# Expert weights of a mixture of experts loaded in 16 KB runs, with transposes that read at a matching step

## The chip, the cores and the metric

The kernel runs on one core of a Trainium2 chip. The metric is the device time of one execution in microseconds (us); less is better. All data is 32-bit float.

## What is computed

One step of a hybrid decoder layer for 288 tokens (256 of a prompt, 32 of running samples): attention and a state-space branch, cross-attention over a memory, and last a mixture of experts. Only the last part is touched by the change. Cut to what matters:

```python
D_MODEL = D_FF = 1024; N_EXPERTS = 32; TOP_K = 4

def moe_ffn(h, w_router, b_router, w_gate_up, b_gate_up, w_down, b_down):
    top_val, top_idx = lax.top_k(tok @ w_router + b_router, TOP_K)
    top_w = softmax(top_val)
    ...
    def expert_block(xe, e):                         # rows routed to expert e
        gu = xe @ w_gate_up[e] + b_gate_up[e]        # (1024, 2048)
        g = minimum(gu[:, 0::2], 7.0)
        u = clip(gu[:, 1::2], -7.0, 7.0)
        act = (u + 1.0) * (g * sigmoid(1.702 * g))
        return act @ w_down[e] + b_down[e]           # (1024, 1024)
    # each token adds the outputs of its 4 experts, weighted by top_w
```

The weights of one expert are 8 MB (w_gate_up) and 4 MB (w_down). They are stored row by row: a row of w_gate_up is 8 KB, a row of w_down 4 KB, and the row is the dimension over which the matmul sums.

## The kernel before

The program is hand-scheduled: each engine has its own list of instructions, and semaphores tie them together. The part before the mixture of experts takes about the first 450 us. Then a loop over the 32 experts runs on TensorE (`expert`, L893 to L955), VectorE (L1459 to L1500), ScalarE (L1781 to L1799) and SyncE, which issues the loads of the weights (`load_expert`, L1980 to L1988, and `next_expert`, L2017). Up to 64 token rows are handled for each expert; the two halves of a row of 1024 values stand in partitions 0 to 63 and 64 to 127, so tiles such as XG (gathered rows) and AC (activations) are 128 x 512.

The weights of an expert come in six loads of 2 MB. Loads 0 to 3 are w_gate_up, 256 rows each; loads 4 and 5 are w_down, 512 rows each. Each goes to its own slot of a ring of six in SBUF; load 0 alternates between slot 0 and a spare tile in the arena, which is why lines of the profile name `ring` or `arena` as the target. A slot is loaded for the next expert when TensorE has used it (`unit_used`). SyncE takes the loads in the order 0 to 5 and waits in that order.

In one load, row t*128 + p goes to partition p as its t-th row (t = 0, 1 for w_gate_up, t = 0 to 3 for w_down). TensorE multiplies chunk k of the sum (128 rows) with `w[:, k % 2, ...]` or `w[:, k % 4, ...]`, so the activations must be turned so that partition p of chunk k holds the value for that same row. That is what the transposes do.

For one expert TensorE runs, in this order:

- gate and up (L907): 8 chunks of 4 matmuls against XT, with the bias of the down projection (L917) after the second chunk, and the scatter of the previous expert's rows (L887) after the second, fourth and sixth
- the gather of the next expert's rows (L869) and half of its biases (L837), while VectorE and ScalarE compute the activations from PSUM (L1484, L1485, L1791, L1487, L1489)
- four transposes of AC (L932), copied to AT by ScalarE (L1794), and the other half of the biases (L837) beside that copy
- the first half of the down projection (L943), three transposes of the selection matrix (L952), four transposes of XG (L878 in `turn_gathered`), copied to XT by ScalarE (L1779), and the second half of the down projection (L943)

A transpose is a matmul with the data as the stationary operand, which a weight load (PEld) reads from SBUF, and an identity matrix as the moving one. In the profile a weight load and a matmul have one record each for a transpose; an ordinary 32-bit matmul has two of each.

Of the kernel before, what the change touches and what calls it, by code (L numbers as in the profile page):

```python
# [22 lines left out]
P = 128  # L23
D = 1024
# [12 lines left out]
NE, FF = 32, 1024  # L37
# [106 lines left out]
def build(nc, a, o):  # L144
# [4 lines left out]
    with ExitStack() as ctx:  # L149
# [5 lines left out]
        def sem(name):  # L155
            if name not in sems:
                sems[name] = ctx.enter_context(nc.semaphore(name))
            return sems[name]
# [14 lines left out]
        PS = ctx.enter_context(nc.psum_tensor("PS", [P, 8, 512], F32))  # L173
# [33 lines left out]
        def slot(name, *dims):  # L207
            v = ring[:, (U[name] if isinstance(name, str) else name) % RING, 0:int(np.prod(dims))]
            if len(dims) == 1:
                return v  # L210
            names = "abcde"[:len(dims)]
            return v.rearrange("p (" + " ".join(names) + ") -> p " + " ".join(names),
                               **{names[i]: dims[i] for i in range(len(dims))})

        ident = cst("ident")
# [60 lines left out]
        XG = ar(13736, 512)  # L276
# [11 lines left out]
        AC = ar(12384, 512)  # L288
        SPARE = ar(14640, 2, 2 * FF)
# [36 lines left out]
        def _(pe):  # L326
# [22 lines left out]
            for m in range(8):  # L349
                last = nc.tensor.transpose(PS[:, 5, m * 24:(m + 1) * 24], SC[0:24, m * P:(m + 1) * P],  # L350
                                           ident[0:24, 0:24])
# [4 lines left out]
            for g, name in enumerate("qkvz"):  # L356
                loaded(name)
                w = slot(name, KT, 512)
                for t in range(2):
                    if 2 * g + t == 5:  # L360
                        pe.wait_ge(sem("conv_state_kept"), 1)
                    for k in range(KT):
                        last = mm(PS[:, 2 * g + t, :], hT[:, k, t * P:(t + 1) * P], w[:, k, :],  # L363
                                  start=k == 0, stop=k == KT - 1)
# [3 lines left out]
            for k in range(KT):  # L368
                for g, name in enumerate("qkvz"):
                    last = mm(PS[32 * g:32 * g + 32, 0, :], hT[:, k, SEQ:NTOK], slot(name, KT, 512)[:, k, :],  # L370
                              start=k == 0, stop=k == KT - 1, tile_position=(0, 32 * g))
# [4 lines left out]
            for t in range(3):  # L376
                for k in range(KT):
                    last = mm(PS[0:ROWS[t], 1, t * 8:t * 8 + 8], hT[:, k, COL0[t]:COL0[t] + ROWS[t]], WDT[:, k, :],
                              start=k == 0, stop=k == KT - 1)
            last.then_inc(sem("dt_raw_ready"), 1)  # L380

            for m in range(8):
# [6 lines left out]
                for k in range(KT):  # L389
                    last = mm(PS[:, bank, 0:NTOK], w[:, k, m % 4 * P:(m % 4 + 1) * P], hT[:, k, :],  # L390
                              start=k == 0, stop=k == KT - 1)
# [3 lines left out]
            for t in range(2):  # L395
                pe.wait_ge(sem("qk_normed"), t + 1)
                pe.wait_ge(sem("xbc_kept"), 16)
                for j in range(2):
                    for p in range(4):
                        last = nc.tensor.transpose(PS[:, 2 * t + j, p * P:(p + 1) * P],  # L400
                                                   QK[:, t, j, 2 * p:2 * p + 2, :].rearrange("p h d -> p (h d)"),
                                                   ident)
                    last.then_inc(sem("qk_turned"), 1)
            pe.wait_ge(sem("qk_normed"), 3)
            for j in range(2):
                r = slice(32 * j, 32 * j + 32)
                for p in range(4):
                    last = nc.tensor.transpose(PS[:, 4 + j, p * NTS:(p + 1) * NTS],
                                               QKS[r, 2 * p:2 * p + 2, :].rearrange("p h d -> p (h d)"),
                                               ident[r, r])  # L410
# [4 lines left out]
            for m in range(8):  # L415
                last = nc.tensor.transpose(PS[0:27, 6 + m // 4, m % 4 * P:(m % 4 + 1) * P], TAIL[:, m, :], ident)
# [5 lines left out]
            for i in range(2):  # L422
                for b in range(4):
                    for c in range(2):
                        p, e = 2 * (b // 2) + c, b % 2
                        nk = (i + 1) * P
                        last = mm(PS[:, 4 * (1 - i) + b, c * 256:c * 256 + nk],
                                  qT[64 * e:64 * e + 64, p, i * P:(i + 1) * P], kT[64 * e:64 * e + 64, p, 0:nk],
                                  start=True, stop=True)
# [3 lines left out]
            for t in range(3):  # L433
                pe.wait_ge(sem("conv_silu_ready"), 8 if t < 2 else 16)
                pe.wait_ge(sem("scores_kept"), 1 if t < 2 else 2)
                if t == 2:
# [3 lines left out]
                    for c in range(3):  # L440
                        n = ROWS[c]
# [3 lines left out]
                        last = mm(PS[0:n, 1, CUM + 32 + c * 8:CUM + 40 + c * 8], tot, DTA[0:n, c, :], start=True, stop=True)  # L445
# [428 lines left out]
            def turn_gathered(n):  # L874

                pe.wait_ge(sem("xg_kept"), n + 1)
                for c in range(4):
                    last = nc.tensor.transpose(PS[:, 2, c * P:(c + 1) * P], XG[:, c * P:(c + 1) * P], ident)  # L878
                last.then_inc(sem("xg_turned"), 1)

            def scatter(n, t, banks=(6, 7)):
# [9 lines left out]
            def expert(it, q, pair, odd):  # L891
# [36 lines left out]
                pe.wait_ge(sem("expert_steps"), 3 * it + 1)  # L928
                gate_up_biases(it + 1, 0)
                pe.wait_ge(sem("act_ready"), it + 2)  # L930
                for c in range(4):
                    last = nc.tensor.transpose(PS[:, 4, c * P:(c + 1) * P], AC[:, c * P:(c + 1) * P], ident)  # L932
                last.then_inc(sem("act_turned"), 1)
                gate_up_biases(it + 1, 1)

# [964 lines left out]
        def _(sp):  # L1900
# [73 lines left out]
                    sp.dma_start(WR[:, :, :], a["w_router"][0].rearrange("(k p) n -> p k n", p=P)  # L1974
                                 ).then_inc(sem("router_loaded"), 16)

            gu = a["w_gate_up"][0].rearrange("e (j t p) n -> e j p t n", p=P, t=2)
            dn = a["w_down"][0].rearrange("e (j t p) n -> e j p t n", p=P, t=4)

            def load_expert(j, e, odd):  # L1980
                src = gu[e, j] if j < 4 else dn[e, j - 4]
                dst = slot(j, 2, 2 * FF) if j < 4 else slot(j, 4, D)
                loaded = f"slot{j}_loaded"
                if j == 0 and odd:
                    dst, loaded = SPARE, "spare_loaded"
                if not isinstance(e, int):
                    src = (gu[bass.ds(e, 1), j] if j < 4 else dn[bass.ds(e, 1), j - 4]).rearrange("a p t n -> (a p) t n")
                sp.dma_start(dst, src).then_inc(sem(loaded), 16)  # L1988


# [101 lines left out]
```

## Time and profile before

| | us |
|---|---|
| time, three runs | 1505.53, 1505.78, 1508.53 |
| median | 1505.78 |
| span of the profiled execution | 1499.6 |
| TensorE (PE) busy | 1416.6 (94%) |
| its weight loads (PEld) | 542.2 (36%) |
| VectorE (DVE) busy | 414.1 (28%) |
| ScalarE (ACT) busy | 279.0 (19%) |
| loaded and stored by DMA | 470.19 MB, mean 314 GB/s |

The median lies 6.2 us above the span of the profiled execution, which begins with its first instruction. The profile counts matmuls as busy from their start to a modelled end, so a full TensorE row says that the engine was never left without work, and not that it ran at its peak. "Clock" is the TensorE clock that was granted, as a share of the full 2.4 GHz; the lower level of 1.2 GHz shows as 0.5. "DMA share" is the mean busy share of the 16 DMA engines.

### The profile page before, as it was taken

The page shows a single profiled execution, that of the slowest core. Times are in us where ns is not written, and L with a number is a line of the kernel's source. Part 1 is how long each engine was busy: PE and PEld are TensorE (multiplying, and loading weights), DVE is VectorE, ACT ScalarE, POOL GpSimd, SP SyncE. Part 2 cuts the span into 40 slices and gives each one's busy share as a digit, 9 for nine tenths or more (in the row PEclk, how much of TensorE's full clock was granted, in tenths as well). Part 3 has the DMA queues.
Part 4 walks back from the last instruction along what each step waited for, and adds up shares of the span by engine and source line. Part 5 has one row for each costly group of instructions (what it writes and reads, how often), then busy time and mean ns, then how long its engine had stood idle before and what let it go on. Part 6 is the DMA issues. An engine that isn't in the chain of part 4 may idle for free.

```text
span 1499.6 us, 16322 instructions
## 1 busy us (share of the span) xinstructions
PE 1416.6 (94%) x6562; PEld 542.2 (36%) x6562; DVE 414.1 (28%) x663; ACT 279.0 (19%) x519; POOL 34.2 (2%) x42
## 2 busy tenths in 40 slices
PE   7997788997788999999999999999999999999998
PEld 3476444344442333333333333333333333333332
DVE  1347720134042222223222222222222222222223
ACT  2135233113321111111111111111111111111110
POOL 0012400000000000000000000000000000000000
PEclk9998778998987999999999999999999999999999
DMA  9151078742183999999999999999999999999992
GB/s 346 72 194 39 1 259 338 255 174 90 56 336 143 368 382 394 377 394 397 399 389 385 400 399 401 391 387 397 397 401 400 381 395 390 382 395 384 382 390 85
DMA packets 95533, 470.19 MB, mean 314 GB/s; under 512 B 6401, under 2 KB 6657, under 8 KB 60660
## 3 DMA queue, kind: packets, MB, share of 16 engines
q1 hardware_dynamic: 93812, 463.69, 78.8%
q0 software_dynamic: 1696, 6.14, 1.3%
q8 instruction: 18, 0.29, 0.1%
q14 instruction: 7, 0.06, 0.0%
HBM read 463.94 MB, written 5.88 MB: 313 GB/s over the span
## 4 chain that ended last, share of the span: by engine, by line
PE 90%; DVE 5%; ACT 4%; issue 1%; DMA 0%; SPq 0%; DVEq 0%; ACTq 0%
PE PS L907 30%; PE PS L943 16%; PE PS L887 7%; PE PS L869 6%; PE PS L837 4%; PE PS L363 4%; PE PS L663 3%; PE PS L390 2%; PE PS L917 2%; PE PS L705 2%; PE PS L878 1%; PE PS L623 1%; PE PS L932 1%; PE PS L952 1%; PE PS L717 1%; ACT arena L1681 1%
## 5 line engine op out<-in xcount | busy, mean ns | idle before, releaser
L907 PE MATMUL PS<-ring,arena 128*64 128x512 f32 x1792 | 410.7, 600 | 0.8 <-ACT arena L1779 0.8
L1463 DVE TENSOR_TENSOR X<-X,PS 128x1024 f32<-128x1024 f32 (+1 forms) x99 | 120.3, 1217 | 695.9 <-PE PS L887 695.9
L943 PE MATMUL PS<-ring,arena 128*64 128x512 f32 x1024 | 241.6, 615 | 0.0
L907 PEld LDWEIGHTS PS<-ring,arena 128*64 128x64 f32 x1792 | 120.6, 137 | 276.1 <-issue 276.1
L1791 ACT ACTIVATE arena<-arena 128x512 f32<-128x512 f32 x32 | 20.1, 629 | 553.9 <-DVE arena L1484 553.9
L943 PEld LDWEIGHTS PS<-ring,arena 128*64 128x64 f32 x1024 | 69.7, 140 | 147.4 <-issue 120.9
L887 PE MATMUL PS<-arena 64*128 64x512 f32 x396 | 111.2, 640 | 0.9 <-ACT arena L1799 0.9
L869 PE MATMUL PS<-arena 128*64 128x512 f32 (+1 forms) x396 | 98.1, 613 | 2.9 <-issue 2.9
L837 PE MATMUL PS<-arena 32*64 32x512 f32 x264 | 71.3, 618 | 0.0
L887 PEld LDWEIGHTS PS<-arena 64*128 64x128 f32 x396 | 30.0, 184 | 80.6 <-issue 80.6
L907 PE MATMUL PS<-arena 128*64 128x512 f32 x256 | 57.6, 592 | 0.0
L363 PE MATMUL PS<-ring,arena 128*128 128x512 f32 x128 | 55.2, 593 | 0.5 <-DVE arena L1026 0.5
L869 PEld LDWEIGHTS PS<-arena 128*64 128x64 f32 (+1 forms) x396 | 25.6, 137 | 68.4 <-issue 68.4
L1484 DVE TENSOR_SCALAR arena<-PS 128x512 f32<-128x512 f32 x32 | 22.1, 691 | 76.0 <-PE PS L907 76.0
L663 PE MATMUL PS<-ring,mixT 128*128 128x512 f32 x96 | 41.7, 594 | 0.0
L1796 ACT COPY arena<-PS 128x288 f32<-128x288 f32 x32 | 12.8, 400 | 153.8 <-PE PS L952 153.8
L1791 ACT ACT_TABLE_LOAD x32 | 41.1, 1283 | 0.6
L1799 ACT COPY arena<-PS 128x512 f32<-128x512 f32 x32 | 18.7, 585 | 96.3 <-PE PS L943 96.3
L363 PEld LDWEIGHTS PS<-ring,arena 128*128 128x128 f32 x128 | 24.2, 190 | 30.7 <-issue 30.1
L917 PE MATMUL PS<-arena 32*64 32x512 f32 x128 | 34.4, 613 | 0.0
L390 PE MATMUL PS<-arena,ring 128*128 128x288 f32 x128 | 33.0, 422 | 0.0
L907 PEld LDWEIGHTS PS<-arena 128*64 128x64 f32 x256 | 18.4, 137 | 36.5 <-issue 36.5
(323 smaller groups left out, 1083.4 us busy)
## 6 DMA issues: line engine op xcount, KB each, us to landing
ring<-in_w_gate_up SPq DMA_DIRECT2D x112, 2048.0 KB, 11.8
ring<-in_w_down SPq DMA_DIRECT2D x64, 2048.0 KB, 10.0
arena<-in_w_gate_up SPq DMA_DIRECT2D x16, 2048.0 KB, 15.0
ring<-in_w_in SPq DMA_DIRECT2D x6, 2048.0 KB, 17.2
ring<-in_cache_win_k SPq DMA_DIRECT2D x8, 1024.0 KB, 7.1
ring<-in_cache_win_v SPq DMA_DIRECT2D x8, 1024.0 KB, 10.8
ring<-in_w_out SPq DMA_DIRECT2D x2, 2048.0 KB, 13.8
ring<-in_cache_mem_k SPq DMA_DIRECT2D x4, 1024.0 KB, 7.7
```

The costliest lines, as they stand in the source:

```text
L363: last = mm(PS[:, 2 * g + t, :], hT[:, k, t * P:(t + 1) * P], w[:, k, :], start=k == 0, stop=k == KT - 1)
L390: last = mm(PS[:, bank, 0:NTOK], w[:, k, m % 4 * P:(m % 4 + 1) * P], hT[:, k, :], start=k == 0, stop=k == KT - 1)
L663: last = mm(PS[:, 2 * t + half, :], lhs[:, k, t * P:(t + 1) * P], w(k), start=k == 0, stop=k == nk - 1)
L705: last = mm(PS[:, MKV_BANKS[n], :], HMT[:, k, t * P:(t + 1) * P], w[:, k, :], start=k == 0, stop=k == KT - 1)
L837: mm(PS[64 * half:64 * half + 64, nb, :], EROW[0:NE, :], BGU[0:NE, c:c + 512], start=True, stop=False, tile_position=(0, 64 * half))
L869: last = mm(PS[64 * half:64 * half + 64, 2, :], SEL[0:m, t, :], XN[0:m, t, half * 512:(half + 1) * 512], start=t == 0, stop=t == 2, tile_p ...
L887: last = mm(PS[:, banks[half], :], SW[r, t * P:(t + 1) * P], YB[r, :], start=True, stop=True)
L907: last = mm(PS[64 * half:64 * half + 64, nb, :], XT[:, k, :], w[:, k % 2, c:c + 512], start=False, stop=k == KT - 1, tile_position=(0, 64 ...
L917: mm(PS[64 * half:64 * half + 64, 5, :], EROW[0:NE, :], BD[0:NE, half * 512:(half + 1) * 512], start=True, stop=False, tile_position=(0, 6 ...
L943: last = mm(PS[64 * half:64 * half + 64, 5, :], AT[:, k % 4, 64 * (k // 4):64 * (k // 4) + 64], w[:, k % 4, half * 512:(half + 1) * 512], ...
L1463: v.tensor_tensor(x, x, PS[0:n, b:b + 2, :], ALU.add).then_inc(sem("scatter_added"), 1)
L1791: s.activation(SG, G1, ACT.Sigmoid, scale=1.702).then_inc(sem("sigmoid_ready"), 1)
```

## The change

The rows of one load are spread over the partitions in another order: partition p takes the neighbouring rows 2p and 2p + 1 of w_gate_up (4p to 4p + 3 of w_down) instead of rows that are 128 apart. In memory these are 16 KB in one run, and both sides of the transfer are now written as one run of 16 KB in each partition. Chunk k of the sum now holds the rows with the same t, so the transposes read every second column of XG and every fourth column of AC. The loads are the same in number, size, order and target, and so are all instructions of the compute engines but for the steps of these two reads.

```diff
             def turn_gathered(n):
 
                 pe.wait_ge(sem("xg_kept"), n + 1)
+                xg = XG.rearrange("s (j p t) -> s j t p", p=P, t=2)
                 for c in range(4):
-                    last = nc.tensor.transpose(PS[:, 2, c * P:(c + 1) * P], XG[:, c * P:(c + 1) * P], ident)
+                    last = nc.tensor.transpose(PS[:, 2, c * P:(c + 1) * P], xg[:, c // 2, c % 2, :], ident)
                 last.then_inc(sem("xg_turned"), 1)
...
                 pe.wait_ge(sem("act_ready"), it + 2)
+                ac = AC.rearrange("s (p t) -> s t p", t=4)
                 for c in range(4):
-                    last = nc.tensor.transpose(PS[:, 4, c * P:(c + 1) * P], AC[:, c * P:(c + 1) * P], ident)
+                    last = nc.tensor.transpose(PS[:, 4, c * P:(c + 1) * P], ac[:, c, :], ident)
                 last.then_inc(sem("act_turned"), 1)
...
-            gu = a["w_gate_up"][0].rearrange("e (j t p) n -> e j p t n", p=P, t=2)
-            dn = a["w_down"][0].rearrange("e (j t p) n -> e j p t n", p=P, t=4)
+            gu = a["w_gate_up"][0].rearrange("e (j p t) n -> e j p t n", p=P, t=2)
+            dn = a["w_down"][0].rearrange("e (j p t) n -> e j p t n", p=P, t=4)
 
             def load_expert(j, e, odd):
                 src = gu[e, j] if j < 4 else dn[e, j - 4]
-                dst = slot(j, 2, 2 * FF) if j < 4 else slot(j, 4, D)
-                loaded = f"slot{j}_loaded"
-                if j == 0 and odd:
-                    dst, loaded = SPARE, "spare_loaded"
+                loaded = "spare_loaded" if j == 0 and odd else f"slot{j}_loaded"
                 if not isinstance(e, int):
                     src = (gu[bass.ds(e, 1), j] if j < 4 else dn[bass.ds(e, 1), j - 4]).rearrange("a p t n -> (a p) t n")
+                width = 2 * 2 * FF if j < 4 else 4 * D
+                dst = SPARE.rearrange("p t n -> p (t n)") if loaded == "spare_loaded" else slot(j, width)
+                src = src.rearrange("p t n -> p (t n)")
                 sp.dma_start(dst, src).then_inc(sem(loaded), 16)
```

## Rows read from the trace of the kernel before

**Rows 1.** The page: engines, the clock and the DMA engines over 40 slices.

```profile
PE 1416.6 (94%) x6562; PEld 542.2 (36%) x6562; DVE 414.1 (28%) x663; ACT 279.0 (19%) x519; POOL 34.2 (2%) x42
...
PEclk9998778998987999999999999999999999999999
DMA  9151078742183999999999999999999999999992
```

**Rows 2.** Windows: engine busy us (instructions), clock, DMA share, GB/s; most of the loop.

```profile
600.00:900.00 300.00, 300.00 (x1343) 93.36 (x1338) 74.34 (x103) 42.34 (x64) 0.00 (x0) 0.99 0.99 393
900.00:1200.00 300.00, 300.00 (x1354) 94.20 (x1352) 73.60 (x105) 45.38 (x70) 0.00 (x0) 1.00 0.99 394
```

**Rows 3.** Waits of SyncE's queue from 600 to 1400 us: total us, times, longest.

```profile
SPq L1988 <- PE PS L907: 396.0, 75, 7.8
SPq L1988 <- PE PS L943: 315.2, 50, 9.8
```

**Rows 4.** TensorE's timeline around one down projection: start, us, line, count.

```profile
930.44 1.45 PE L869 MATMUL PS<-arena 128*64 128x512 f32 x5
...
901.33 1.02 PE L837 MATMUL PS<-arena 32*64 32x512 f32 x4
902.28 0.66 PE L932 MATMUL PS<-CN,arena 128*128 128x128 f32 x4
902.87 1.07 PE L837 MATMUL PS<-arena 32*64 32x512 f32 x4
903.87 3.65 PE L943 MATMUL PS<-ring,arena 128*64 128x512 f32 x16
...
908.00 0.66 PE L878 MATMUL PS<-CN,arena 128*128 128x128 f32 x4
908.58 3.65 PE L943 MATMUL PS<-ring,arena 128*64 128x512 f32 x16
912.07 3.60 PE L907 MATMUL PS<-ring,arena 128*64 128x512 f32 x16
```

**Rows 5.** The timeline of SyncE's queue: loads of w_down, two per expert, from 875.86 us.

```profile
875.86 5.08 SPq L1988 DMA_DIRECT2D ring<-in_w_down  x2
...
907.70 5.08 SPq L1988 DMA_DIRECT2D ring<-in_w_down  x2
...
1226.05 5.08 SPq L1988 DMA_DIRECT2D ring<-in_w_down  x2
...
1259.54 5.08 SPq L1988 DMA_DIRECT2D ring<-in_w_down  x2
```

**Rows 6.** DMA view from 600 to 1400 us: loads, KB each, median us from issue to landing.

```profile
ring<-in_w_gate_up SPq DMA_DIRECT2D x88, 2048.0 KB, 11.9
ring<-in_w_down SPq DMA_DIRECT2D x50, 2048.0 KB, 10.0
arena<-in_w_gate_up SPq DMA_DIRECT2D x12, 2048.0 KB, 15.0
```

**Rows 7.** Windows inside one expert, columns as in Rows 2: loads back to back.

```profile
1236.20:1258.30 22.10, 22.10 (x92) 6.55 (x92) 7.80 (x11) 1.80 (x3) 0.00 (x0) 0.92 1.02 424
1258.30:1261.70 3.40, 3.40 (x19) 1.38 (x17) 0.00 (x0) 0.99 (x2) 0.00 (x0) 1.00 0.44 154
```

**Rows 8.** Instruction groups by form from 600 to 1400 us: count, busy us, mean ns, idle before.

```profile
L907 PEld LDWEIGHTS PS<-ring,arena 128*64 128x64 f32 x1379 | 92.5, 136 | 210.6 <-issue 210.6
L887 PEld LDWEIGHTS PS<-arena 64*128 64x128 f32 x300 | 22.6, 184 | 60.9 <-issue 60.9
L878 PEld LDWEIGHTS PS<-CN,arena 128*128 128x128 f32 x100 | 10.5, 140 | 1.0
L932 PEld LDWEIGHTS PS<-CN,arena 128*128 128x128 f32 x100 | 10.4, 140 | 20.3 <-DVE arena L1489 20.3
L932 PE MATMUL PS<-CN,arena 128*128 128x128 f32 x100 | 16.4, 286 | 0.0
```

**Rows 9.** Instruction groups of VectorE by form, whole span: operands read with a step or without.

```profile
L1487 DVE TENSOR_TENSOR arena<-arena 128x512 f32<-128x512 f32 x32 | 22.2, 693 | 3.1
L1484 DVE TENSOR_SCALAR arena<-PS 128x512 f32<-128x512 f32 x32 | 22.1, 691 | 76.0 <-PE PS L907 76.0
L1036 DVE TENSOR_REDUCE small<-arena 128x4 f32<-128x512 f32 x2 | 1.4, 686 | 0.1
L1434 DVE TENSOR_REDUCE arena<-arena 128x96 f32<-128x384 f32 x1 | 0.8, 801 | 0.0
```

**Rows 10.** Windows around one fall of the clock, columns as in Rows 2.

```profile
1251.80:1253.50 1.70, 1.70 (x10) 0.61 (x8) 1.40 (x4) 0.85 (x2) 0.00 (x0) 1.00 0.97 405
1253.50:1255.20 1.70, 1.70 (x6) 0.30 (x4) 0.00 (x0) 0.25 (x1) 0.00 (x0) 0.57 1.05 439
```

## The prediction

> **What bounds the kernel now.** I began with the page [rows 1]. From the 14th slice on, that is from some 490 us, TensorE and the DMA engines both stand at 9 tenths or more. So there are two candidates for the bound of the expert loop, and the change touches both: it makes the loads easier and perhaps the transposes harder. The windows [rows 2] confirm the tie: 393 and 394 GB/s with a DMA share of 0.99, and TensorE busy for 300.00 of 300 us. A share does not say who waits for whom, so I went to the waits next. From 600 to 1400 us SyncE's queue, which issues the loads, stood waiting for TensorE's L907 and L943 for 396.0 + 315.2 = 711 us of 800 [rows 3]. It waits because the slot is still being read. TensorE has no wait for a transfer in that list; in its timeline [rows 4] each group starts where the one before it ends, short of what is pipelined. The loads of w_down of neighbouring experts start at 875.86 and 907.70 us [rows 5], a period of 31.84 us, and it repeats to 0.01 us for nearly all experts. A loop that waited for memory would not be that even. TensorE is the bound; the DMA engines only look full.
>
> How near are they to being the bound? An expert is six loads of 2048 KB, 12.58 MB. In 31.84 us that is 395 GB/s. In a stretch where loads were queued back to back they moved 424 GB/s [rows 7], at which an expert takes 29.7 us. So the transfers have 31.84 - 29.7 = 2.1 us (7%) to spare for each expert. They also have slack in time: a slot is loaded again right after its last use and is used next a period later, less the 3.6 us for which a use lasts, so some 28 us ahead, while the loads land in a median of 10.0, 11.9 and 15.0 us [rows 6]. Some 13 us are left.
>
> **The change part by part.**
>
> *The loads.* Each of the 128 loads of w_gate_up goes from 256 runs of 8 KB to 128 of 16 KB, each of the 64 of w_down from 512 of 4 KB to 128 of 16 KB. That is 128 x 128 + 64 x 384 = 40960 runs fewer. Issue, order, waits and bytes stay. Whatever that gives is hidden: TensorE waits for no load, and SyncE would only wait longer for TensorE. I take a gain of 0. What hides it is the 28 us of lead, and it would take a load that lands 13 us later to uncover it. If a landing came 2 us sooner, nothing would use it, since a slot's next load starts with TensorE's last read. In the prologue the first expert's weights are asked for while TensorE is still in the memory attention, and the loop starts behind the routing, so nothing is gained there either. From below, a loss, if long runs were slower: that has its own case, below.
>
> *The transposes of AC (L932), every fourth column.* No row of the trace shows TensorE reading with a step, so I bound it. A transpose's weight load takes 140 ns and its matmul 286 ns on average [rows 8]. Four of them take 0.66 us together [rows 4], of which the last matmul is some 0.27: they follow one another at (0.66 - 0.27) / 3 = 0.13 us. The four loads are busy for 10.4 us / 25 = 0.42 us of that, so loads overlap each other and the matmuls. Low end: the step is free, 0. For: L1484 reads every second element of its operand in 691 ns and L1487 neighbouring ones in 693 ns [rows 9], though that is another engine and for L1484 PSUM. High end: L1434 reduces 384 elements that lie 32 apart in 801 ns. L1036 reduces 512 neighbouring ones in 686; scaled to 384, with 0.15 us taken as a fixed part (my guess at it), that is 0.15 + 0.536 x 384 / 512 = 0.55 us. The step costs 0.25 us for 384 elements, 0.65 ns for each. A weight load of 128 columns would take 83 ns more, four of them 0.33 us. Between them lies TensorE's own row: an ordinary load of 64 columns takes 136 ns and one of 128 columns 184 ns [rows 8], so 64 more ordinary columns cost 48 ns. If a column read at a step takes as much longer as this, a transposing load goes from 140 to about 190 ns. I take this value, because it is the same engine and port. How much of the 50 ns is exposed? The first load of the group has nothing of its group before it and cannot hide; the other three are loaded while the matmul before them runs (0.13 us apart, 286 ns long), so I count them as hidden. That is 0.05 us for each expert. All four exposed would be 0.20. The delay is in full on the path: ScalarE's copy L1794 and the down projection L943 come behind it, with 27 us of L943 and L907 behind those and no wait in which it could vanish.
>
> *The transposes of XG (L878), every second column.* The same four loads of 140 ns. L1484 is the nearest row in the size of the step, and it pays nothing, so I take 0; the high end is again 0.33 us. Behind them TensorE goes on with L943 at once [rows 4], and XT is needed only 3.5 us later, so only time on TensorE itself counts.
>
> At these two reads a rule of the Trainium skill speaks against the change. *SBUF — State Buffer*, "Door 1: The DMA port swizzle", says that SBUF has lines of 16 bytes and that full bandwidth needs two accesses or more in a line, each crossing to a new line paying a penalty. A step of two floats meets a line twice, a step of four floats once, so by it L878 is free and L932 pays. The page gives no size for the penalty; no row of this trace has a TensorE read that tests it.
>
> *Sum.* Span 1499.6 + 32 x 0.05 = 1501.2; with the 6.2 us between span and median, 1507.4 us.
>
> **The clock.** Five experts took about 33.5 us instead of 31.84: one from 1226.05 to 1259.54 [rows 5], where the granted clock fell to 0.57 in one window and stood at 1.00 in the window before [rows 10]. The fall is from 2.4 to 1.2 GHz and costs 33.49 - 31.84 = 1.65 us each time, some 8 us in all. What came before it was the stretch with L837, the transposes L932 and the waiting for the activations, which is the same in every expert, and most of them pass it without a fall. So another period, or a longer stretch of transposes, may bring falls or spare them. The three times before, 1505.53, 1505.78 and 1508.53, lie up to two falls apart. I leave the count at five and put one or two falls, 1.65 to 3.3 us, into the range on either side.
>
> **The rivals.**
>
> 1. *The step is paid in the open.* A transposing load then needs all its extra time on TensorE, for AC alone: 0.20 us for each expert by TensorE's own row, 0.33 by L1434's, so 6.4 to 10.6 us, 1512.2 to 1516.4 us. It decides from 0.1 us on, where 3 us are reached. For it: loads and matmuls of a transpose are short, and with a load stretched beyond the 0.13 us between them the load sets the pace. The line rule of the Trainium skill's page named above leads here. Against it: 286 ns of matmul to hide behind. Chance 0.19.
> 2. *More falls of the clock.* The mechanism above, with a period that meets the low stretch more often: two to five more falls, 3.3 to 8.3 us on top of 1505.8 to 1507.4, so 1509 to 1515.7 us. For it: five falls came in two groups, which looks like a beat that a small change of period shifts. Chance 0.11.
> 3. *Long runs are slower.* The loop then becomes bound by its loads once they move less than 395 GB/s. At 380 GB/s an expert takes 33.1 us, 1.27 us more, and 31 of them give 39 us: about 1545 us. Against it: shorter runs are not what limits the rate in rows 7, and 7% must be lost first. Chance 0.05.
> 4. *Faster.* Either falls of the clock go away (all five: 8.3 us, so 1497.5 us; two: 1502.5), or TensorE's reads suffer from the many short writes in a way that no wait shows. For the latter nothing speaks: where the DMA share was 0.44 [rows 7] TensorE went no faster. Chance 0.07.
> 5. *The change does not do what it says.* The queue cuts the runs back to pieces of the old size, and the step costs nothing: 1505.8 us. Chance 0.06.
>
> **How the numbers follow.** My forecast, a cost of 0 to 0.05 us per expert with about as many falls as before, has a chance of 0.52 and gives 1507.4 us. A measurement of this kernel can tell about 0.2%, 3.0 us, from no change, so "same" runs from 1502.8 to 1508.8. Of the forecast's 0.52 a fall or two more puts 0.05 above that and fewer falls put 0.03 below; 0.44 is same, and with case 5 same is 0.50. Slower is 0.05 + 0.19 + 0.11 + 0.05 = 0.40, faster 0.03 + 0.07 = 0.10. The range reaches from two falls fewer than now, 1502.5, to the high end of case 1 and a little of case 2 beside it, 1517. It leaves out case 3 and most of case 4, 0.05 + 0.06, and some 0.05 of cases 1 and 2 together.
>
> **What the changed kernel's profile would show.** The page should count some 54600 DMA packets instead of 95533; a count near the old one is case 5. The mean of L932's and L878's weight loads tells the price of the step: 140 ns means none, about 190 on L932 alone the value I took. The group of four at L932 should last 0.71 us instead of 0.66 if the first load is exposed, 0.86 or more in case 1. The distance between loads of w_down of neighbouring experts should be 31.84 to 31.90 us; 32.04 or more is case 1. The number of experts with 33.5 us counts the falls. SyncE should wait for L907 and L943 as long as before or longer, and the DMA share should drop from 0.99 towards 29.7 / 31.84 = 0.93 if runs get cheaper; waits of L907 or L943 for a load would be case 3. The prediction is wrong if TensorE was in truth paced by the loads: then its groups of 16 matmuls would get shorter than 3.65 us.

## The result: slower by 0.95%

| | before | after |
|---|---|---|
| median of 4 runs, us | 1506.19 | 1520.5 |
| lowest and highest | 1505.53, 1508.53 | 1517.3, 1525.58 |
| span of the profiled execution | 1499.6 | 1519.6 |

The ratio is 1.0095, with a 95% interval from 1.0078 to 1.0113. The forecast of 1507.4 us was too low, and 1520.5 lies 3.5 us above the range.

### The profile page after: what moved, and what is told of

Read it like the earlier page. It is cut to its first block, busy times and chain, and to the rows that moved or that the text cites. A ratio compares the mean times of both kernels' runs of the same rounds, so it can differ in the third digit from the quotient of the medians.

```text
span 1519.6 us, 16322 instructions
## 1 busy us (share of the span) xinstructions
PE 1435.0 (94%) x6562; PEld 554.8 (37%) x6562; DVE 415.9 (27%) x663; ACT 279.3 (18%) x519; POOL 34.2 (2%) x42
## 2 busy tenths in 40 slices
DMA packets 54573, 470.19 MB, mean 309 GB/s; under 512 B 6401, under 2 KB 6657, under 8 KB 27892
## 4 chain that ended last, share of the span: by engine, by line
PE 90%; DVE 5%; ACT 3%; issue 1%; DMA 0%; SPq 0%; DVEq 0%; ACTq 0%
PE PS L908 30%; PE PS L945 16%; PE PS L888 7%; PE PS L869 6%; PE PS L837 4%; PE PS L363 4%; PE PS L663 3%; PE PS L390 2%; PE PS L918 2%; PE PS L705 2%; PE PS L879 2%; PE PS L934 1%; PE PS L623 1%; PE PS L954 1%; PE PS L717 1%; ACT arena L1683 1%
## 5 line engine op out<-in xcount | busy, mean ns | idle before, releaser
L908 PE MATMUL PS<-ring,arena 128*64 128x512 f32 x1792 | 410.7, 600 | 0.8 <-ACT arena L1781 0.8
L945 PE MATMUL PS<-ring,arena 128*64 128x512 f32 x1024 | 251.7, 637 | 0.0
L837 PE MATMUL PS<-arena 32*64 32x512 f32 x264 | 71.3, 618 | 0.0
L908 PEld LDWEIGHTS PS<-arena 128*64 128x64 f32 x256 | 18.4, 137 | 36.5 <-issue 36.5
## 6 DMA issues: line engine op xcount, KB each, us to landing
ring<-in_w_gate_up SPq DMA_DIRECT2D x112, 2048.0 KB, 10.1
```

The costliest lines, as they stand in the source:

```text
L837: mm(PS[64 * half:64 * half + 64, nb, :], EROW[0:NE, :], BGU[0:NE, c:c + 512], start=True, stop=False, tile_position=(0, 64 * half))
L908: last = mm(PS[64 * half:64 * half + 64, nb, :], XT[:, k, :], w[:, k % 2, c:c + 512], start=False, stop=k == KT - 1, tile_position=(0, 64 ...
L945: last = mm(PS[64 * half:64 * half + 64, 5, :], AT[:, k % 4, 64 * (k // 4):64 * (k // 4) + 64], w[:, k % 4, half * 512:(half + 1) * 512], ...
```

## The profile after

The page of the changed kernel: engines, clock and DMA over 40 slices, and the DMA totals.

```profile
PE 1435.0 (94%) x6562; PEld 554.8 (37%) x6562; DVE 415.9 (27%) x663; ACT 279.3 (18%) x519; POOL 34.2 (2%) x42
...
PEclk9998778998988999999999999999999999999999
DMA  9151078742174999999899999999999999999991
...
DMA packets 54573, 470.19 MB, mean 309 GB/s; under 512 B 6401, under 2 KB 6657, under 8 KB 27892
```

That line for the kernel before:

```profile
DMA packets 95533, 470.19 MB, mean 314 GB/s; under 512 B 6401, under 2 KB 6657, under 8 KB 60660
```

The change did what it says: 54573 packets for the same bytes, just the 95533 - 40960 that the runs of 16 KB give. TensorE ran the same 6562 matmul records and was busy 18.4 us longer. The loads did become cheaper, and nobody was waiting for that. These are windows with the columns of rows 2, the waits of SyncE's queue from 600 to 1400 us, and the loads in the DMA view of the same stretch:

```profile
600.00:900.00 300.00, 300.00 (x1325) 95.12 (x1321) 72.13 (x101) 42.44 (x64) 0.00 (x0) 0.99 0.95 389
...
SPq L1990 <- PE PS L908: 399.9, 75, 7.9
SPq L1990 <- PE PS L945: 315.9, 48, 10.0
...
ring<-in_w_gate_up SPq DMA_DIRECT2D x87, 2048.0 KB, 10.2
ring<-in_w_down SPq DMA_DIRECT2D x48, 2048.0 KB, 8.1
```

The DMA share fell from 0.99 to 0.95 [rows 2], a load of w_gate_up lands in 10.2 us instead of 11.9 and one of w_down in 8.1 instead of 10.0 [rows 6]. SyncE waited for TensorE for 716 us of 800, before for 711 [rows 3]. So TensorE is the bound as before, and the loss must be on it. The groups of the two transposes, by form, from 600 to 1400 us (count, busy us, mean ns):

```profile
L879 PE MATMUL PS<-CN,arena 128*128 128x128 f32 x96 | 17.9, 309 | 0.0
L934 PE MATMUL PS<-CN,arena 128*128 128x128 f32 x96 | 17.9, 309 | 0.0
...
L879 PEld LDWEIGHTS PS<-CN,arena 128*128 128x128 f32 x96 | 13.4, 208 | 1.0
L934 PEld LDWEIGHTS PS<-CN,arena 128*128 128x128 f32 x96 | 13.4, 208 | 19.5 <-DVE arena L1491 19.5
```

L879 turns XG at a step of two, L934 turns AC at a step of four (L878 and L932 of before). Their weight loads take 208 ns instead of 140 [rows 8], at both steps. TensorE's timeline over one down projection shows what of that is exposed, and something more:

```profile
976.08 0.75 PE L934 MATMUL PS<-CN,arena 128*128 128x128 f32 x4
976.76 1.07 PE L837 MATMUL PS<-arena 32*64 32x512 f32 x4
977.76 5.35 PE L945 MATMUL PS<-ring,arena 128*64 128x512 f32 x16
...
983.59 0.75 PE L879 MATMUL PS<-CN,arena 128*128 128x128 f32 x4
984.26 3.65 PE L945 MATMUL PS<-ring,arena 128*64 128x512 f32 x16
```

Each group of four transposes takes 0.75 us instead of 0.66 [rows 4]. Where the 0.09 us arise is seen in the first load and the first two matmuls of such a group, before and then after (timelines of PEld and of PE, each narrowed to these instructions):

```profile
902.28 0.14 PEld L932 LDWEIGHTS PS<-CN,arena 128*128 128x128 f32 x1 [0.81 <-DVE arena L1489]
...
902.28 0.44 PE L932 MATMUL PS<-CN,arena 128*128 128x128 f32 x2
```

```profile
1009.79 0.20 PEld L934 LDWEIGHTS PS<-CN,arena 128*128 128x128 f32 x1 [0.81 <-DVE arena L1491]
...
1009.80 0.51 PE L934 MATMUL PS<-CN,arena 128*128 128x128 f32 x2
```

The first load takes 0.20 us instead of 0.14 and delays the second matmul by as much. In the single records of all 32 groups the median from the first matmul to the second is 223 ns instead of 164, and each of the three distances behind it is 11 ns longer (109, 109, 202 ns before; 120, 120, 213 after). So 0.06 us are the first load and 3 x 0.01 the other three.

The first half of the down projection took 5.35 us in the expert above where the second took 3.65. The clock had fallen: it stood at 1.00 ahead of that half and at 0.51 in it (columns as in rows 2).

```profile
976.00:977.70 1.70, 1.70 (x10) 0.75 (x8) 0.92 (x2) 0.59 (x1) 0.00 (x0) 1.00 0.96 405
977.80:981.10 3.30, 3.30 (x10) 0.95 (x10) 0.00 (x0) 0.00 (x0) 0.00 (x0) 0.51 0.96 412
```

How often that happens stands in SyncE's timeline, in the loads of w_down:

```profile
949.58 5.14 SPq L1990 DMA_DIRECT2D ring<-in_w_down  x2
...
983.29 5.13 SPq L1990 DMA_DIRECT2D ring<-in_w_down  x2
...
1015.31 5.14 SPq L1990 DMA_DIRECT2D ring<-in_w_down  x2
...
1047.33 5.14 SPq L1990 DMA_DIRECT2D ring<-in_w_down  x2
...
1079.35 5.14 SPq L1990 DMA_DIRECT2D ring<-in_w_down  x2
...
1113.05 5.13 SPq L1990 DMA_DIRECT2D ring<-in_w_down  x2
```

An expert without a fall takes 32.02 us (1015.31 to 1047.33), 0.18 more than the 31.84 of before [rows 5], which is the two times 0.09 of the transposes. Here it takes 33.71 and 33.70 us once in four experts. Of the 30 distances in the trace 10 are long, and the last expert has a fall that no distance shows; before it was 5 and none. A fall costs 33.70 - 32.02 = 1.68 us.

The two spans differ by 20.0 us. The transposes are 32 x 0.18 = 5.8 of that and six more falls 6 x 1.68 = 10.1. The other 4.0 lie ahead of the loop, in code that is the same. The first gather in the timelines of before, of after and of p1_permuted_copies (below):

```profile
452.54 5.58 PE L869 MATMUL PS<-arena 128*64 128x512 f32 x12 [2.94 <-issue]
```

```profile
456.51 5.58 PE L869 MATMUL PS<-arena 128*64 128x512 f32 x12 [2.93 <-issue]
```

```profile
459.59 5.09 PE L869 MATMUL PS<-arena 128*64 128x512 f32 x12 [2.90 <-issue]
```

p1 is not slower than before, and s1 and s2 (below), which have one half of the change each, start it at 460.07 and 452.70 us. So these 4 us look like what one profiled execution differs from the next, and not like the change. The profiled execution of before was also a quick one: in every other profiled execution the span is 2.0 us below the time, which puts this one at some 1501.6 us, under all four of the table. Between the medians lie 14.3 us and not 20.0; less the 5.8 of the transposes that leaves 8.5 us, or about five more falls by estimate, since the falls of those executions were not counted. Runs of one kernel differ by the start and by the number of falls: 23 runs of the kernel before, in the first series below, lay between 1501.24 and 1509.82 us, median 1507.35.

## Experiments

The theory behind the first series: the strided weight load and the falls it brings are the whole loss, and the loads have no part in it. The rival is that the long runs disturb TensorE's reads. The falls of the clock come as a second question: do they depend on the period of the loop, or on what stands ahead of the down projection?

| kernel | median us | ratio to before, 95% interval | period us | falls in 30 distances |
|---|---|---|---|---|
| s1_steps_only | 1523.79 | 1.0098 (1.008 to 1.0116) | 32.02 | 10 |
| s2_runs_only | 1505.69 | 0.9992 (0.9983 to 1.0001) | 31.84 | 7 |
| s3_ac_step | 1521.94 | 1.0114 (1.0089 to 1.0139) | 31.93 | 12 |
| s4_xg_step | 1514.43 | 1.0043 (1.0027 to 1.0059) | 31.93 | 8 |
| p1_permuted_copies | 1507.76 | 0.9994 (0.998 to 1.0009) | 31.84 | 5 |
| d2_two_more | 1523.08 | 1.0098 (1.0075 to 1.0121) | 32.06 | 9 |
| f1_bias_rows | 1494.4 | 0.9908 (0.9891 to 0.9926) | 31.69 | 0 |
| f2_bias_rows_permuted | 1492.7 | 0.9892 (0.9873 to 0.9912) | 31.69 | 0 |
| a1_change_bias_rows | 1498.83 | 0.9941 (0.9922 to 0.996) | 31.88 | 0 |
| f3_gather_rows | 1478.42 | 0.9814 (0.9796 to 0.9832) | 31.40 | 0 |
| m1_short_old_runs | 1427.31 | 0.9488 (0.9463 to 0.9514) | see below | see below |
| m2_short_long_runs | 1403.14 | 0.932 (0.9299 to 0.934) | see below | see below |

**The steps alone, and the runs alone.** s1 is the kernel before with the two `transpose` lines of the change. s2 is the changed kernel with the two `transpose` lines of before.

> The loads are those of before (runs of 8 and 4 KB); only the transposes of XG and AC read at a step of 2 and of 4, so the rows meet the wrong weights and the experts' outputs are other values; the work is the same. Theory A, the steps carry the whole loss, 0.18 us per expert plus more falls of the clock: period 32.02 us, weight loads of both groups 208 ns, 7 to 10 falls, 1514 to 1522 us. Theory B, the long runs carry it (their writes disturb TensorE's reads): weight loads at 140 ns, period 31.84 us, 1504 to 1509 us.

> The loads are those of the change (runs of 16 KB); the transposes read without a step as before, so the rows meet the wrong weights and the experts' outputs are other values; the work is the same. Theory A (steps): weight loads 140 ns, period 31.84 us, 3 to 6 falls, 1503 to 1509 us, and loads that land in 10.1 instead of 11.9 us change nothing. Theory B (runs): weight loads 208 ns, period 32.02 us, 1514 to 1522 us.

The group of L934's loads in s1 and of L932's in s2, from 600 to 1400 us:

```profile
L934 PEld LDWEIGHTS PS<-CN,arena 128*128 128x128 f32 x96 | 13.4, 208 | 19.5 <-DVE arena L1491 19.5
```

```profile
L932 PEld LDWEIGHTS PS<-CN,arena 128*128 128x128 f32 x100 | 10.4, 140 | 20.3 <-DVE arena L1489 20.3
```

s1 has the changed kernel's period and falls, with the old loads; s2 has the time of before, with the new ones (0.9992, interval to 1.0001). The loss is the steps. Theory B falls. One thing more is seen here: s2 had seven falls where before and p1 had five, at the same period. A count from one profiled execution is good to some two falls.

**One step at a time.** Each is the kernel before with one edit.

First s3, a step of four, then s4, a step of two:

```diff
+                ac = AC.rearrange("s (p t) -> s t p", t=4)
                 for c in range(4):
-                    last = nc.tensor.transpose(PS[:, 4, c * P:(c + 1) * P], AC[:, c * P:(c + 1) * P], ident)
+                    last = nc.tensor.transpose(PS[:, 4, c * P:(c + 1) * P], ac[:, c, :], ident)
```

```diff
+                xg = XG.rearrange("s (j p t) -> s j t p", p=P, t=2)
                 for c in range(4):
-                    last = nc.tensor.transpose(PS[:, 2, c * P:(c + 1) * P], XG[:, c * P:(c + 1) * P], ident)
+                    last = nc.tensor.transpose(PS[:, 2, c * P:(c + 1) * P], xg[:, c // 2, c % 2, :], ident)
```

> Loads of before; only the transposes of AC read at a step, of 4. The rows of the down projection meet the wrong weights, so outputs are other values. If the price is the same for both steps, as in the profile of the change: period 31.84 + 0.09 = 31.93 us, AC's weight loads 208 ns, XG's 140. By a rule of two accesses in a line of 16 bytes only AC would pay: then this run has the whole 0.18 us, 32.02 us. The falls of the clock: between 3 and 10, I cannot say better; time 1508 to 1520 us.

> Loads of before; only the transposes of XG read at a step, of 2. The rows of gate and up meet the wrong weights, so outputs are other values. Same price for both steps: period 31.93 us, XG's weight loads 208 ns. By the rule of two accesses in a line it is free: period 31.84 us and 1504 to 1509 us. Time with the same price: 1508 to 1520 us, depending on the falls of the clock. If a fall needs the longer stretch right ahead of L943's first half, this run has about five falls and run s3_ac_step more; if only the period matters, both have the same number, since their periods are equal.

The two groups of weight loads in s3 (first fence) and in s4:

```profile
L933 PEld LDWEIGHTS PS<-CN,arena 128*128 128x128 f32 x100 | 14.0, 209 | 20.3 <-DVE arena L1490 20.3
...
L878 PEld LDWEIGHTS PS<-CN,arena 128*128 128x128 f32 x96 | 10.0, 140 | 1.0
```

```profile
L879 PEld LDWEIGHTS PS<-CN,arena 128*128 128x128 f32 x96 | 13.3, 208 | 1.0
...
L933 PEld LDWEIGHTS PS<-CN,arena 128*128 128x128 f32 x100 | 10.5, 140 | 20.3 <-DVE arena L1490 20.3
```

A step of four costs 209 ns a load, a step of two 208; each adds 0.09 us to the period. The rule of the Trainium skill (*SBUF — State Buffer*, "Door 1: The DMA port swizzle") that full bandwidth needs two accesses or more in a line of 16 bytes would, as the prediction read it, make the step of two free. It is not, so for this read the measurement decides against that reading. The periods are equal, yet s3 had 12 falls and 1521.94 us, s4 had 8 and 1514.43, with intervals of the ratio that do not touch. The mean granted clock of the single executions agrees with the times: 0.943 to 0.953 in s3, 0.951 to 0.958 in s4. So the period is not all: 0.09 us more right ahead of the first half of the down projection brought more falls in these runs than 0.09 us more between its halves. I had expected about five falls for s4 in that case; it had eight, and of the 7.1 us between it and the median of before, 1507.35, the step explains 32 x 0.09 = 2.9.

**Is it the stride or the time?** d2 has no step, and repeats one transpose behind each group, that of XG and that of AC:

```diff
+                last = nc.tensor.transpose(PS[:, 2, 3 * P:4 * P], XG[:, 3 * P:4 * P], ident)
...
+                last = nc.tensor.transpose(PS[:, 4, 3 * P:4 * P], AC[:, 3 * P:4 * P], ident)
```

> The kernel before, with one repeated transpose (no step) behind each of the two groups, which writes the same values to the same place: a longer period with all weight loads at 140 ns. Expected 0.11 to 0.13 us for each, a period of 32.06 to 32.10 us, so 7 to 8 us by the period alone, 1513 to 1515 us at five falls. If the falls depend on the period and on the length of the stretch with transposes and not on strided reads, their number is another one than five here too, 7 to 12, and the time 1516 to 1526 us; if strided reads are what brings them, it stays near five to seven.

Two more ordinary transposes cost 0.22 us for each expert and brought nine falls. A longer stretch of transposes, and with it a longer period, does that by itself; the strided read is only one way to get there.

**The new order of rows without strided reads by TensorE.** p1 takes the 16 KB runs and lets the copies that run anyway put the columns in place.

```diff
-                s.copy(XG, PS[:, 2, :]).then_inc(sem("xg_kept"), 1)
+                s.copy(XG.rearrange("s (j t p) -> s j t p", j=2, t=2),
+                       PS[:, 2, :].rearrange("s (j p t) -> s j t p", j=2, t=2)).then_inc(sem("xg_kept"), 1)
...
-                    v.scalar_tensor_tensor(AC, U1.rearrange("p b c -> p (b c)"), 1.0, SG.rearrange("p b c -> p (b c)"),
+                    v.scalar_tensor_tensor(AC.rearrange("s (t p) -> s t p", t=4),
+                                           U1.rearrange("p b c -> p (b c)").rearrange("s (p t) -> s t p", t=4), 1.0,
+                                           SG.rearrange("p b c -> p (b c)").rearrange("s (p t) -> s t p", t=4),
```

> Runs of 16 KB as in the change; the transposes read without a step, because ScalarE's copy from PSUM to XG and VectorE's last activation step into AC already place the columns in the order that the transposes want (the copies now read PSUM or SBUF at a step). It computes what the reference does. Theory A (the loss is TensorE's strided weight load and what it does to the clock): weight loads 140 ns, period 31.84 us, about five falls, 1503 to 1509 us, since ScalarE and VectorE have time to spare (0.3 us at least between AC and the transposes); if VectorE's step grows by over 0.3 us it delays the transposes and the period shows it. Rival (any reordering of these rows costs the same somewhere): 1514 us or more.

The two copies in p1, of VectorE and ScalarE, from 600 to 1400 us:

```profile
L1489 DVE SCALAR_TENSOR_TENSOR arena<-arena 128x512 f32<-128x512 f32 x25 | 27.7, 1107 | 0.9
```

```profile
L1777 ACT COPY arena<-PS 128x512 f32<-128x512 f32 x25 | 14.7, 587 | 34.1 <-PE PS L869 34.1
```

ScalarE's copy reads PSUM at a step of two in 587 ns, as before without one (585). VectorE's step at a step of four grew from 692 to 1107 ns. The period is 31.84 all the same: the 0.41 us fit in TensorE's gather and biases that run beside it, so there was more room there than the 0.3 us that I had expected. The time is that of before, 0.9994.

**Where the falls come from.** f1 is the kernel before with its bias matmuls over all 128 rows; f2 is p1 with the same edit.

```diff
-  mm(PS[64 * half:64 * half + 64, nb, :], EROW[0:NE, :], BGU[0:NE, c:c + 512],
+  mm(PS[64 * half:64 * half + 64, nb, :], EROW, BGU[:, c:c + 512],
...
-  mm(PS[64 * half:64 * half + 64, 5, :], EROW[0:NE, :], BD[0:NE, half * 512:(half + 1) * 512],
+  mm(PS[64 * half:64 * half + 64, 5, :], EROW, BD[:, half * 512:(half + 1) * 512],
...
+            step(v.memset(EROW[32:64], 0.0))
+            step(v.memset(EROW[64:128], 0.0))
+            settle()
             expert_row(0)
```

The two memsets run once, ahead of the loop. The other 96 rows of the bias operands BGU and BD are not cleared: they hold what earlier tiles left there, and the zeros cancel it as long as it is finite.

> The kernel before with one thing changed: the bias matmuls of L837 and L917 sum over 128 rows instead of 32, with zeros in the other 96 rows of the selecting operand; same count, columns and time for each matmul, same result. It asks if the falls of the clock come from the small matmuls beside the transposes. If the rows in use count: fewer falls, down to 0 in the loop, so 5 x 1.65 = 8 us less, 1497 to 1502 us. If not: 3 to 8 falls and 1503 to 1510 us.

> Both together: runs of 16 KB, transposes without a step after permuting copies, and bias matmuls over 128 rows. If f1 helps this is as fast as f1, 1497 to 1502 us; if not, as before, 1503 to 1510 us. The longer runs should add nothing, as TensorE sets the pace.

The window over most of the loop (columns as in rows 2), of the changed kernel and of f1, and two matmul groups in f1's timeline:

```profile
500.00:1460.00 960.00, 960.00 (x4213) 304.49 (x4211) 231.24 (x323) 136.16 (x204) 0.00 (x0) 0.98 0.94 386
```

```profile
500.00:1460.00 960.00, 960.00 (x4332) 304.40 (x4330) 237.80 (x333) 140.31 (x211) 0.00 (x0) 1.00 1.00 396
...
932.92 1.08 PE L837 MATMUL PS<-arena 128*64 128x512 f32 x4
933.83 3.60 PE L943 MATMUL PS<-ring,arena 128*64 128x512 f32 x16
```

No fall is left in the loop, and the time is 0.9908 and 0.9892 of before. These were better than the 1497 to 1502 us that I expected, and the rest is in the period: 31.69 instead of 31.84 us. Five falls of 1.65 us and 32 x 0.15 us of period make 13.1 us, where the medians of f1 and of before differ by 13.5. The down projection starts 0.91 us after the second L837 group (932.92 to 933.83) where it was 1.00 before (902.87 to 903.87 [rows 4]). So part of the gain is a quicker passage from one group to the next where both sum over 128 rows; more on it at f3. f1 and f2 cannot be told apart (1494.4 and 1492.7 us): the long runs add nothing while TensorE sets the pace.

a1 is the changed kernel with the same edit and parts the two terms of the loss.

> The changed kernel (runs of 16 KB, transposes at a step) with the bias matmuls over 128 rows, as in f1_bias_rows, where no fall of the clock was left in the loop and the period was 31.69 us. It parts the two terms of the loss. If the falls are gone here too, the step alone is left: period 31.69 + 0.18 = 31.87 us and 32 x 0.18 = 5.8 us above f2_bias_rows_permuted, which has the same loads and no step, so 1498 to 1500 us. If the strided loads bring falls of their own, they remain here: one in four experts, some 13 us more, 1511 us or more.

With no falls the step alone is left: period 31.88 instead of 31.69. The medians give 1498.83 - 1492.7 = 6.1 us above f2, where 32 x 0.18 = 5.8 had been expected; that this fits so well is in part luck, since the six times of each spread over 6 and 9 us and the two series had other medians of the kernel before, 1505.53 and 1507.87. The period is the firm number. So strided reads bring no falls where the matmuls of 32 rows beside them are gone. Nor is it the new period that keeps the clock up in f1: the kernels with 128 rows had no fall at 31.40, 31.69 and 31.88 us, and those with 32 rows had five to twelve at 31.84, 31.93, 32.02 and 32.06.

f3 goes one step further, with the third tile of the gather over 128 rows (`m = P` instead of `m = ROWS[t]` in `gather`).

> f2_bias_rows_permuted, and the third tile of the gather (L869, 32 rows) also over 128 rows, with zeros in the selecting operand for the other 96. Falls in the loop are gone already, so nothing can be won there. But f1's period was 0.15 us shorter than that of before, more than the falls explain: if changing between 32 and 128 rows costs TensorE time, this saves some more, 0.05 to 0.15 us per expert, 1488 to 1491 us; if not, 1492.7 us as f2.

Measured 1478.42 us, 0.9814 of before, some 10 us better than I had expected. The timelines of f2 and then of f3, one gather and the biases behind it:

```profile
1241.82 2.89 PE L869 MATMUL PS<-arena 128*64 128x512 f32 x12
1244.64 1.08 PE L837 MATMUL PS<-arena 128*64 128x512 f32 x4
1245.65 0.65 PE L932 MATMUL PS<-CN,arena 128*128 128x128 f32 x4
```

```profile
920.23 2.74 PE L869 MATMUL PS<-arena 128*64 128x512 f32 x12
922.80 1.03 PE L837 MATMUL PS<-arena 128*64 128x512 f32 x4
923.76 0.66 PE L932 MATMUL PS<-CN,arena 128*128 128x128 f32 x4
```

From one start to the next f2 needs 2.82 and 1.01 us, f3 2.57 and 0.96, for the same matmuls and columns. These 0.30 us are the whole difference of the periods, 31.69 and 31.40: a sequence that goes from 128 rows to 32 and back is slower than one that stays at 128. In the single records of f2 the pairs of matmuls start 0.43 us apart while the rows stay the same, and 0.53 and then 0.48 us apart at each change of rows, so a change costs 0.15 us. What in TensorE takes that time is not shown by these runs. Over 32 experts the period gives 9.3 us. The spans of the two profiled executions differ by 10.0 us, 1486.6 and 1476.6. The medians, from two series, differ by 14.3; the 4.3 more are less than the 9 us over which f2's own times spread. f3 is the fastest version, and beats both kernels.

**Would the long runs pay where the loads set the pace?** m1 and m2 leave out a quarter of the gate and up matmuls, so that TensorE needs less time than the loads.

```diff
-  for nb, half in halves:
+  for nb, half in halves[0:2] if k % 2 == 0 else halves:
```

> The loads of before (runs of 8 and 4 KB), no steps, but half of the column blocks of gate and up left out for every second chunk (a quarter of the L907 matmuls), so TensorE has some 3.6 us less for each expert, 28.2 us: now the loads should set the pace. Outputs are other values. Expected: TensorE waits for slots, DMA share 1.0, and a period of 12.58 MB / 424 GB/s = 29.7 us; 31 x 2.1 us less than before and no less than that: about 1440 us.

> As m1_short_old_runs with runs of 16 KB. Theory A (long runs are cheaper for the DMA engines, but in the full kernel nobody waits for them): period 29.1 to 29.5 us, so 6 to 18 us faster than m1. Rival (their cost is bytes alone, the lower DMA share in the changed kernel's profile means nothing): the same as m1 within 3 us.

Windows of m1, with its wait for the loads from 600 to 1300 us, and then of m2:

```profile
600.00:900.00 300.00, 292.63 (x1299) 90.63 (x1297) 78.61 (x110) 47.52 (x72) 0.00 (x0) 0.99 1.02 418
900.00:1200.00 300.00, 289.01 (x1276) 89.06 (x1274) 78.57 (x110) 46.53 (x70) 0.00 (x0) 0.99 1.02 418
...
PEld PS L907 <- DMA ring<-in_w_gate_up: 59.2, 47, 2.0
```

```profile
600.00:900.00 300.00, 300.00 (x1323) 92.92 (x1323) 78.76 (x111) 49.80 (x75) 0.00 (x0) 0.98 1.01 428
900.00:1200.00 300.00, 298.27 (x1316) 91.63 (x1314) 81.46 (x114) 46.73 (x71) 0.00 (x0) 0.99 1.01 429
```

With runs of 8 and 4 KB TensorE waited 59.2 us for loads and they moved 418 GB/s, that is 30.1 us for an expert. With runs of 16 KB they moved 429, and TensorE was hardly kept waiting at first: its experts mostly take 28.4 us. From 1100 to 1400 us the lead is used up and it waits 16.6 us for loads too; experts then take up to 29.4 us, against 12.58 MB / 429 GB/s = 29.3. 24 us lie between the two, 1427.31 and 1403.14, more than the 6 to 18 that I gave; both traces have seven falls, so the clock is not the reason. m1 itself was 13 us faster than my 1440, since its first ten experts or so live on the lead that the loads have and also take 28.4 us. The gain of the change is real; it lies where this kernel has no use for it.

## Why the prediction was wrong

- **The bound** was read rightly. TensorE sets the pace, the DMA engines only look full, and loads that land 2 us sooner change nothing: s2 is at 0.9992.
- **The count of packets**, some 54600, was right to the last packet (54573). Case 5 is out.
- **AC's transposes**: this term was mis-sized, 0.05 us where 0.09 were measured. The mechanism was mostly right: the first load of a group is exposed, and it gave 0.06 us. The value I took for a load, 190 ns, was near (208 or 209). What failed is "the other three are loaded while the matmul before them runs (...), so I count them as hidden": each of the three still lets 0.01 us through. Of the 4 x 68 = 272 ns a third is exposed.
- **XG's transposes**: this term was put at nothing, after a row of another engine that reads PSUM. They cost the same 0.09 us. Together 0.18 instead of 0.05 us for each expert, 5.8 us instead of 1.6. That is nearly the low end of case 1, though not for case 1's reason, which has all four loads in the open.
- **The falls of the clock**: the size of one, 1.65 us, was right, and so was that a longer stretch may bring more. Their number was left at five with one or two on either side, and more of them was held as a rival of its own with 0.11. That was the larger error: 10.1 of the 20.0 us between the profiles, and the 8.5 us that the transposes leave of the 14.3 between the medians. The forecast was 13.1 us too low, and the transposes' term accounts for 4.2 of that. The prediction named itself what ties the two cases: the stretch with the transposes comes ahead of each fall, and case 1 makes just that stretch longer. They were added as if they excluded each other; had they been taken together, the high end would have been 5.8 + 8.3 us over 1505.8, some 1520. Why this stretch brings a fall in one expert and not in the next stays open; the runs show only that matmuls of 32 rows have part in it (f1, f2, a1).
- **The chances**: slower had 0.40 and same 0.50. The line rule of the Trainium skill that the prediction named spoke against the change and so pointed the right way, with the wrong split between the two reads.
- **Case 3**, slower long runs, is out: m2 shows them faster.

## What to carry to other kernels

A DMA share of 0.99 does not make the loads the bound: look who waits. Where they are the bound, long runs are worth having (429 against 418 GB/s here), and the reordering that they need should be put on a copy that runs anyway on an engine with time to spare, not on the reads of the engine that sets the pace. A cost on that engine is more than its own length when it lies in a stretch after which the clock tends to fall; and here matmuls of 32 rows beside transposes could be filled up with zero rows to 128 at no cost in time, which took all falls out of the loop and with the gather brought 0.9814.

## What was not expected of the hardware

- A transposing weight load of 128 columns takes 140 ns from neighbouring elements and 208 ns at a step of two or of four; the two steps cost the same.
- In a group of four transposes the first load's extra time shows in full, 0.06 us, and each later one's with 0.01 us.
- ScalarE reads PSUM at a step of two in 587 ns against 585. VectorE reading SBUF at a step of four took 1107 ns against 692.
- A sequence of matmuls that changes between 32 and 128 rows is slower than one that stays at 128: with the biases at 128 rows, the gather took 2.82 us to the next start with its third tile at 32 rows and 2.57 with all at 128. Each change cost 0.15 us.
- The granted clock stood at 1.00 over 960 us of the loop in f1, and fell to 1.2 GHz for ten experts of thirty in the changed kernel, with the same matmuls but for the rows of L837 and L917 and the steps. With the steps and 128 rows (a1) there was no fall either.
